# Dense value sums for two of ten expert units, and a third unit's gathered sum drawn out over two stages

### Which function is being tuned?

```python
idx = jnp.take_along_axis(cand_i, best_pos, axis=-1)      # 8 heads x 16 picks of 16384 experts, for each token
g = jax.nn.softmax(best_s, axis=-1)
ue = u[idx]
ve = v[idx]
a = jax.nn.gelu(jnp.einsum('nd,nhkd->nhk', xb, ue))
return jnp.einsum('nhk,nhkd->nd', g * a, ve)
```

### What was edited?

For units 7 and 8 no `v` rows are gathered. Instead the kernel reads all 16384 `v` rows of layer 1 once, as 128 chunks of 128 rows (512 KB each, by SyncE's queue into five slots), and multiplies each chunk by two dense tables of weights, one for each unit: 128 rows of the chunk x 128 tokens, two matmuls of 128x512 for each unit and chunk. A table is built token by token: VectorE compares the row number within its chunk of each of the token's 128 picks with 0 to 127 (`marks`, four tokens at a time), compares the number of its chunk with 0 to 127 and multiplies by the pick's weight (`blocks`, one token at a time), TensorE multiplies the two, and ScalarE copies the result from PSUM into the table. Unit 7's table is built in stage 8, unit 8's in stage 9, each woven between the score reductions of that stage; the chunks are summed in stage 9 after both. Unit 6's gathered sum, which had stage 7, now has 12 of its 32 steps in stage 7 and 20 in stage 8. The `u` ring is four slots in stage 9, and five in stage 8, where it had eight in both. Several semaphores are merged under one name.

```diff
-U_RINGS = [4] + [5] * 7 + [8] * 2
+U_RINGS = [4] + [5] * 8 + [4]
-ALONE = UNITS - 3
+ALONE = UNITS - 1
+SHARED = (UNITS - 3, UNITS - 2)
+DRAWN = UNITS - 4
+DRAWN_FIRST = 12
+CHUNK_SLOTS = 5
...
+        tables = [[A[:, 14368:14368 + 128 * 128]], [A[:, 4096:4096 + 128 * 80], A[:, 35616:35616 + 128 * 48]]]
+        marks = [A[:, at:at + 512] for at in (30752, 31264)]
+        blocks = [x for x in (A[:, 31776:32288], A[:, 32288:32800], G[:, 0:512], G[:, 512:1024])]
+        chunk_slot = [A[:, 33568:34592], A[:, 34592:35616], xt[PT], xt[0], G_mix]
+        Y_shared = [P[:, 6:8, :], P[:, 0:2, :]]
...
+        def values_of(stage):
+
+            if stage == DRAWN + 1:
+                return DRAWN, 0, DRAWN_FIRST
+            if stage == DRAWN + 2:
+                return DRAWN, DRAWN_FIRST, STRIDE
+            if stage - 1 in SHARED:
+                return stage - 1, 0, 0
+            return stage - 1, 0, STRIDE
...
+            for c in range(NKEYS):
+                slot, last = c % CHUNK_SLOTS, UNITS - 1
+                if c >= CHUNK_SLOTS:
+                    sp.wait_ge(sem("chunks_summed"), c - CHUNK_SLOTS + 1)
...
+                else:
+                    sp.wait_ge(sem("picks_spread"), 64)
+                load(chunk_slot[slot], a["uv1"].rearrange("(c p) (x n) -> c x p n", p=128, x=2)[c, 1], f"chunk{slot}_loaded")
...
+            def fill_table(x):
+
+                pe.wait_ge(sem("scores_copied"), UNITS)
+                for g in range(32 * x, 32 * x + 32):
+                    pe.wait_ge(sem("rows_marked"), g + 1)
+                    pe.wait_ge(sem("blocks_weighed"), g + 1)
+                    if g >= 2:
+                        pe.wait_ge(sem("table_copied"), g - 1)
+                    for q in range(4):
+                        at = slice(128 * q, 128 * q + 128)
+                        ins = pe.matmul(P[:, 2 + g % 2, at], marks[g % 2][:, at], blocks[g % 4][:, at], start=True, stop=True, skip_group_check=True)
+                    ins.then_inc(sem("picks_spread"), 1)
+                    yield
+
+            def sum_chunks():
+
+                pe.wait_ge(sem("table_copied"), 64)
+                pe.wait_ge(sem("experts_added"), DRAWN + 1)
+                pe.wait_ge(sem("expertsT_ready"), UNITS)
+                for c in range(NKEYS):
+                    slot = c % CHUNK_SLOTS
+                    pe.wait_ge(sem(f"chunk{slot}_loaded"), 16 * (c // CHUNK_SLOTS + 1))
+                    for x in range(2):
+                        table = tables[x][0][:, c, :] if c < tables[x][0].shape[1] else tables[x][1][:, c - tables[x][0].shape[1], :]
+                        for b in range(2):
+                            ins = pe.matmul(Y_shared[x][:, b, :], table, chunk_slot[slot][:, 512 * b:512 * b + 512],
+                                            start=(c == 0), stop=(c == NKEYS - 1), skip_group_check=True)
+                    ins.then_inc(sem("chunks_summed"), 1)
...
+            def copy_table(g):
+
+                x, turn = g // 32, g % 32
+                act.wait_ge(sem("picks_spread"), g + 1)
+                src = P[:, 2 + g % 2, :].rearrange("p (n a) -> p a n", n=4)
+                lo = 0
+                for part in tables[x]:
+                    ins = act.copy(part[:, :, 4 * turn:4 * turn + 4], src[:, lo:lo + part.shape[1], :])
+                    lo += part.shape[1]
+                ins.then_inc(sem("table_copied"), 1)
...
+            def weigh_blocks(x):
+
+                for n in range(128):
+                    g, q = 32 * x + n // 4, n % 4
+                    if q == 0:
+                        if g >= 2:
+                            dve.wait_ge(sem("picks_spread"), g - 1)
+                        dve.tensor_tensor(marks[g % 2].rearrange("p (n b) -> p n b", n=4), bc(numbers.unsqueeze(1), [128, 4, NKEYS]),
+                                          bc(row_of[x][:, n - n % 4:n - n % 4 + 4].unsqueeze(2), [128, 4, NKEYS]), ALU.is_equal).then_inc(sem("rows_marked"), 1)
+                    ins = dve.tensor_scalar(blocks[g % 4][:, 128 * q:128 * q + 128], numbers, block_of[x][:, n:n + 1], weightT[:, n:n + 1],
+                                            ALU.is_equal, ALU.mult)
+                    if q == 3:
+                        ins.then_inc(sem("blocks_weighed"), 1)
+                    yield
...
+                        if stage == UNITS - 2 and e >= 40:
+                            pull(blocks_of_unit, 2)
+                        elif stage == UNITS - 1 and e >= 4:
+                            pull(blocks_of_unit, 4)
...
             weigh(*place(UNITS - 1))
+            add_experts(*place(SHARED[0]))
             spread_weights(*place(UNITS - 1))
-            add_experts(*place(UNITS - 2))
+            add_experts(*place(SHARED[1]))
...
-                if u == UNITS - 1 and i >= LAST_SLOTS:
+                if u == UNITS - 1 and i < V_SLOTS:
+                    pool.wait_ge(sem("chunks_summed"), C * (i + 1))
+                elif u == UNITS - 1 and i >= LAST_SLOTS:
                     pool.wait_ge(sem("values_added"), added_at(u) + (i - LAST_SLOTS) // together(u) + 1)
```

More of the change, by code:

```diff
@@ L120, in matrix @@
             return A[:, at:at + c * n].rearrange("p (c n) -> p c n", c=c)
[L123 removed]
+        u_slot = [A[:, at:at + D] for at in (0, D, 2 * D, 3 * D, 33568)]
         v_slot = [A[:, D * b:D * (b + 1)] for b in range(4, 4 + V_SLOTS)]
[L125 to L126 removed]
+        spreads = [A[:, at:at + 2080] for at in (12288, 30752)]
         w_pq = matrix(14368, D, C)
@@ L332, in added_at, with pieces_spread, spread_of, weightT_of @@
         def added_at(u, rows=0):
-            return sum(ROWS[ORDER[i % TILES]] // together(i) for i in range(u)) + (rows // together(u) if rows else 0)
+            return sum(ROWS[ORDER[i % TILES]] // together(i) for i in range(u) if i not in SHARED) + (rows // together(u) if rows else 0)
         def v_at(u):
-            return sum(ROWS[ORDER[i % TILES]] for i in range(u))
+            return sum(ROWS[ORDER[i % TILES]] for i in range(u) if i not in SHARED)
+        def pieces_spread(u):
+            return 4 * sum(i not in SHARED for i in range(u))
+        def spread_of(u):
+            return spreads[u == UNITS - 1]
+        def weightT_of(u):
+            return drawn_weightT if u == DRAWN else weightT
+        def values_of(stage):
[6 more added lines that the diff above has]
+            return stage - 1, 0, STRIDE
         def row_slot(u, i):
@@ L583, in _ @@
             rows_of_selection()
-            load(o["bk_s"][0:PAST - DEC, :], a["past_k"][DEC:PAST, :], "kept_past_stored")
-            load(o["bv_s"][0:PAST - DEC, :], a["past_v"][DEC:PAST, :], "kept_past_stored")
+            load(o["bk_s"][0:PAST - DEC, :], a["past_k"][DEC:PAST, :], "y_stored")
+            load(o["bv_s"][0:PAST - DEC, :], a["past_v"][DEC:PAST, :], "y_stored")
             for u in range(1, UNITS):
@@ L623, in _, with store_result @@
             gate_row(G_ffn, "ffn1", 0, "ffn_gate_loaded")
-            for k, t in enumerate(ORDER):
+            def store_result(k):
+                t = ORDER[k]
                 sp.wait_ge(sem("experts_added"), unit(1, k) + 1)
                 load(o["y_p"][rows_of(t), :] if t < PT else o["y_s"], xt[t][0:ROWS[t], :], "y_stored")
-            sp.wait_ge(sem("y_stored"), 16 * TILES)
-            sp.wait_ge(sem("kept_past_stored"), 32)
+            sp.wait_ge(sem("y_stored"), 32)
+            store_result(0)
+            for c in range(NKEYS):
+                slot, last = c % CHUNK_SLOTS, UNITS - 1
+                if c >= CHUNK_SLOTS:
+                    sp.wait_ge(sem("chunks_summed"), c - CHUNK_SLOTS + 1)
+                elif slot == 0:
+                    sp.wait_ge(sem("dots_done"), u_at(last))
+                elif slot == 1:
+                    sp.wait_ge(sem("row_placed"), last - PLACED + 1)
+                    sp.wait_ge(sem("dots_done"), u_at(last) + 4)
+                elif slot == 2:
+                    sp.wait_ge(sem("y_stored"), 32 + 16)
+                elif slot == 3:
+                    store_result(1)
+                    sp.wait_ge(sem("y_stored"), 32 + 16 * 2)
+                else:
+                    sp.wait_ge(sem("picks_spread"), 64)
+                load(chunk_slot[slot], a["uv1"].rearrange("(c p) (x n) -> c x p n", p=128, x=2)[c, 1], f"chunk{slot}_loaded")
+            for k in range(2, TILES):
+                store_result(k)
+            sp.wait_ge(sem("y_stored"), 32 + 16 * TILES)
         @block.tensor
@@ L846, in attention @@
                 if layer == 1:
-                    for name in ("bkT_copied", "bqT_copied", "bv_copied"):
-                        pe.wait_ge(sem(name), k + 1)
+                    pe.wait_ge(sem("bT_copied"), 2 * k + 2)
+                    pe.wait_ge(sem("bv_copied"), k + 1)
                 for i in range(HEADS + 3):
@@ L1007, in add_values @@
                             w = STRIDE * ((m * js + j) % WINDOW) + STRIDE - 1 - m
```

(101 more changed lines are left out.)

97 lines of the change are left out of this document (55 added, 42 removed).

### What does the profiler show before the change?

One profiled execution on the slowest core, in us unless ns is written; L12 is line 12 of the kernel. 1 busy time (PEld: TensorE's weight loads), 2 busy tenths in 40 slices (PEclk: granted clock), 3 DMA queues, 4 the chain that ended last, 5 costly groups with the idle time before them and its releaser, 6 DMA issues.

```text
span 3909.6 us, 31780 instructions
## 1 busy us (share of the span) xinstructions
PE 2609.5 (67%) x9649; PEld 955.0 (24%) x9649; DVE 2331.7 (60%) x5876; ACT 525.4 (13%) x1288; POOL 2248.2 (58%) x2374
## 2 busy tenths in 40 slices
PE   6878673765555464656466666766656787777799
PEld 2344440332222111222122232222213221111122
DVE  2227688795766457655763565786567567744410
ACT  2234420111110101110011011111101100000000
POOL 1111436656666646665666566456665677777766
PEclk8789876877687786678677878977868899999999
DMA  8845888999999999999999999999999999999999
GB/s 338 321 143 166 300 271 299 387 343 395 403 401 408 415 416 395 397 410 413 406 404 356 406 398 400 407 397 400 414 415 412 392 415 415 415 415 415 416 405 374
DMA packets 482008, 1475.82 MB, mean 377 GB/s; under 512 B 59008, under 2 KB 135344, under 8 KB 481168
## 3 DMA queue, kind: packets, MB, share of 16 engines
q0 software_dynamic: 347792, 1268.25, 82.5%
q1 hardware_dynamic: 108464, 193.49, 13.4%
q10 hardware_dynamic: 25584, 12.06, 1.1%
HBM read 1448.97 MB, written 26.21 MB: 377 GB/s over the span
## 4 chain that ended last, share of the span: by engine, by line
DMA 41%; POOL 18%; PE 17%; DVE 14%; issue 9%; ACT 1%; SPq 0%; ACTq 0%; DVEq 0%; POOLq 0%
DMA A<-in_uv,A 38%; POOL A L2068 9%; POOL A L2088 9%; PE P L1008 8%; DVE A L1889 7%; PE P L916 2%; PE P L726 1%; PE P L663 1%; PE P L745 1%; DVE A L1775 1%; DVE A L1778 1%; PE P L878 1%; DVE A L1777 1%; PE P L700 1%; PE P L693 1%
## 5 line engine op out<-in xcount | busy, mean ns | idle before, releaser
L1008 PE MATMUL P<-A 128*32 128x512 f32 x4608 | 1313.5, 808 | 981.0 <-DMA A<-in_uv,A 952.6
L1889 DVE CUSTOM_DVE_ANT_0 A<-P,A 128x1024 f32<-128x1024 f32 x1052 | 1281.2, 1224 | 999.2 <-DMA A<-in_uv,A 990.1
L2068 POOL DMA_INDIRECT A<-in_uv,A x1152 | 1110.9, 964 | 730.7 <-DVE A L1889 477.5
L2088 POOL DMA_INDIRECT A<-in_uv,A x1152 | 1091.8, 948 | 566.3 <-issue 297.0
L1008 PEld LDWEIGHTS P<-A 128*32 128x32 f32 x4608 | 268.2, 132 | 1829.3 <-issue 1409.6
L1027 PE MATMUL P<-A 128*128 128x512 f32 (+1 forms) x480 | 231.9, 623 | 23.5 <-DMA A<-in_w_kv 15.7
L878 PE MATMUL P<-A 128*128 128x128 f32 (+2 forms) x832 | 151.5, 316 | 79.4 <-DVE A L1738 78.6
L916 PE MATMUL P<-A 128*128 128x512 f32 (+1 forms) x320 | 168.0, 664 | 15.3 <-DMA A<-in_w_oB 9.2
L865 PE MATMUL P<-A 96*64 96x320 f32 (+9 forms) x320 | 151.4, 575 | 27.8 <-DMA A<-kBp_scratch 15.1
L892 PE MATMUL P<-A 128*64 128x128 f32 (+2 forms) x832 | 135.4, 299 | 35.5 <-ACT A L1371 34.9
L878 PEld LDWEIGHTS P<-A 128*128 128x128 f32 (+2 forms) x832 | 120.1, 211 | 144.4 <-DVE A L1738 100.3
(11 more groups left out here) (190 smaller groups left out, 2138.8 us busy)
## 6 DMA issues: line engine op xcount, KB each, us to landing
A<-in_ada_w POOLq DMA_DIRECT2D x28, 2048.0 KB, 9.7
A<-in_w_kv SPq DMA_DIRECT2D x80, 512.0 KB, 8.7
A<-in_uv,A POOLq DMA_INDIRECT x2304, 10.2
A<-in_w_oA SPq DMA_DIRECT2D x40, 512.0 KB, 7.1
A<-in_w_q SPq DMA_DIRECT2D x40, 512.0 KB, 7.9
A<-in_w_oB SPq DMA_DIRECT2D x40, 512.0 KB, 9.8
A<-in_p_w_q SPq DMA_DIRECT2D x2, 4096.0 KB, 16.2
A<-in_p_w_q SPq DMA_DIRECT2D x8, 512.0 KB, 5.4
```

Source lines behind the costliest of these rows:

```text
L1008: ins = pe.matmul(Y[32 * j:32 * j + 32, b, :], spread[:, w:w + STRIDE], row[:, 512 * b:512 * b + 512], start=(m == 0), stop=(m == STRIDE - ...
L1889: dve.tensor_tensor_reduce(u_slot[b], row, u_slot[b], 1.0, 0.0, ALU.mult, ALU.add, dots[u % 2][:, j:j + 1]).then_inc(sem("dots_done"), 1)
L2068: pool.indirect_dma_start(u_slot[b], None, table, bass.IndirectOffsetOnAxis(ap=expert[u % 2][:, j:j + 1], axis=0)).then_inc(sem(u_gathered ...
L2088: pool.indirect_dma_start(row, None, table, bass.IndirectOffsetOnAxis(ap=expertT[u % 3][:, n:n + 1], axis=0)).then_inc(sem(name), 16)
```

### How fast was the old version?

| | before |
|---|---|
| median of 3 runs | 3907.62 us (3903.35 to 3914.67) |
| the profiled execution's own time | 3911.45 us |
| its span in the profile | 3909.6 us |
| TensorE matmul busy | 2609.5 us, 67% |
| VectorE busy | 2331.7 us, 60% |
| GpSimd busy | 2248.2 us, 58% |
| ScalarE busy | 525.4 us, 13% |
| moved by DMA | 1475.82 MB, mean 377 GB/s |
| share of the gathers' queue (software_dynamic) | 1268.25 MB, 82.5% |
| chain that ended last | DMA 41%, GpSimd 18%, TensorE 17%, VectorE 14% |

### What was expected?

The prediction took gathers (DMA) to bound the kernel from stage 7 on. Stages 7 to 10 summed 240 + 295 + 410 + 161 = 1106 against 1185 us, 79 less; with a few given back, 3838 us, range 3780 to 3900.

### Faster or slower?

The kernel now needs 4.5% more time.

| | before | after |
|---|---|---|
| median | 3906.02 us (3901.96 to 3914.67, 8 runs) | 4081.3 us (4072.67 to 4091.94, 8 runs) |
| ratio | | 1.0447, 95% interval 1.0432 to 1.0463 |
| span of the profiled execution | 3909.6 us | 4084.4 us |
| moved by DMA | 1475.82 MB, mean 377 GB/s | 1408.80 MB, mean 345 GB/s |

The change made the kernel 175 us slower, though it moves 67 MB less. The page of after shows where to look: its 40 slices of 102 us, in tenths, of TensorE's busy share, its granted clock and the DMA share.

A forecast was written before the change was run, and what follows sets the result against it.

The forecast's parts named there:

- the price of a matmul: Stage 9, chunk sums on TensorE: a matmul of 128x512 costs 0.535 us, from (3144.7 - 3128.1)/31.
- just under: Stage 9: 512 matmuls take TensorE 274 us, slightly less than the 290 us of DMA for 92 gathers and 128 chunks.
- the forecast for stage 9: Stage 9: 120 us of opening, then 290 us of gathers and chunks sharing the DMA, 410 us in all.
- The way to a loss that the prediction named: Stage 9: unhidden weight loads make a chunk cost TensorE about 4 x 0.78 us; stage 520, kernel about 3940 us; slower 0.11.
- 295 was forecast: Stage 8: 208 gathers take 275 us, VectorE has 224 + 62 us, with small waits 295 us.
- 240 was forecast: Stage 7: 128 + 48 gathers take 232 us, with 218 us of VectorE work beside them; 240 us.
- priced a stage at 338 us and 256 gathers: Full stage before: 256 gathers of 512 KB in 338 us, so 1.32 us for one gather.
- the 1185 us that the prediction set its sum against: Stages 7 to 10 before: 1185 us, against a forecast sum of 1106 us after, 79 less.
- The gathers were the bound before: From stage 7 on, before: DMA share 1.02 to 1.03 in stages 7 to 9 and 0.98 in stage 10.
- a table was to cost VectorE 62 us: Stages 8 and 9: 64 marks at 0.69 us and 256 blocks at 0.31 us, 62 us for each unit.
- 120 forecast: Opening of stage 9: 36 score reductions at 1.22 us, 62 us of table work, about 14 us of small steps; 120 us.
- 161 forecast: Stage 10: starts with about 12 rows already there, so 116 x 1.32 + 8 = 161 us.

The follow-up runs named there:

- narrow comparisons: Against the changed kernel, in 28 of 32 four-token groups of each table the comparisons work on 8 of 128 columns; 4042.91 us, ratio 1.0353 to before.

### Why was the prediction wrong?

The forecast was 3838 us, 68 less than before; the kernel took 4081 us, 175 more. Only the last four stages differ: unit 7's table is built in stage 8, unit 8's in the opening of stage 9, then the 128 chunks are multiplied by both, and stage 10 sums unit 9.

**The main cause.** The dense sums are 512 float32 matmuls of 128x128 weights over 512 columns. TensorE needs 441 us for them at the full granted clock, the 2.4 GHz level, and they cannot start until both tables are finished, 102 us into stage 9. The gathers that could run beside them last another 200 us; for the remaining 240 us DMA is at half its share (0.50, 167 GB/s). With one of the two tables multiplied, everything else equal, the stretch fell from 441 to 303 us and the kernel to 3938 us (1.0083 of before). With the matmuls kept and 123 of 128 chunk loads gone it stayed at 4081 us. So 138 to 143 of the 175 us, by the stretch or by the whole kernel, are time that TensorE takes beyond what the transfers of the stretch need.

**The step that failed: the price of a matmul.** The prediction took 0.535 us for one, from 32 records of the same shape between 3128.1 and 3144.7 us, called the sums 274 us and so "just under" the 290 us of DMA. But that line of the code issues 16 matmuls (eight weight tiles for each of two halves), not 32: a float32 matmul leaves two records. And the two halves do not stand together: value sums lie between them and stretch the mean. The last 15 records of the first half, by themselves:

```profile
L950 PE MATMUL P<-A x15: 592/592/592, 3128.6 to 3134.6; 128*128 128x512 f32 x15
```

Its records came every 0.429 us, so 0.858 us for a matmul at a granted clock of 1.00; the chunks showed 0.861, the same price. The page of before said so too, in its 4608 records of the value sums where the units' loops issue 2304. With 0.861 in the sum the forecast for stage 9 would have been 120 + 441 us, and the total about 3990 us: slower. The way to a loss that the prediction named, weight loads that are not hidden behind the matmuls, had the right size for stage 9 by luck (520 us; it took 543), since its reason was not there: under the chunks each weight load took 190 ns and was over 239 ns before the matmul that used it began. The table matmuls of the opening say the same: with 128 columns at half the clock they came every 0.427 us, half of 0.858, as a quarter of the columns at half the clock would, with nothing left for the weights.

The Trainium skill, FP8 and Floating Point Precision, section TensorE Precision Notes, says that true FP32 takes four passes through the array. The trace agrees: 0.861 us at 2.4 GHz is 2066 cycles for 512 columns, four for each.

**What the dense matmuls replaced cost TensorE as much, but lay under the gathers.** 512 matmuls of 128x32 weights went and 512 of 128x128 came. The old ones of units 7 and 8 were done row by row, as each gathered row landed. In stages 8 and 9 of before (groups of TensorE's instructions from 3082.4 and from 3411.8 us; busy us and mean ns stand behind the first bar, the engine's idle time before them behind the second):

```profile
L1008 PE MATMUL P<-A 128*32 128x512 f32 x524 | 233.6, 626 | 80.5 <-DMA A<-in_uv,A 76.7 <-DVE X L1945 3.7
L1008 PE MATMUL P<-A 128*32 128x512 f32 x512 | 241.1, 612 | 83.2 <-DMA A<-in_uv,A 78.5 <-DVE X L1945 4.7
```

That is 475 us of TensorE's time, against 441 for the dense sums. But it was spread over 655 us in which DMA was full (1.02 and 1.03), so that the transfers and not TensorE set the length of the stages; the dense sums stand in one piece behind both tables.

Sums of this kind can be quicker, though those of units 7 and 8 were not: unit 6's are issued four rows together, each to its own 32 partitions of the result. In stage 8 of after, eight of them (16 records, four row groups times two halves) took 3.64 us, 0.455 us each for 512 columns, while just behind them four table matmuls of 128 columns took 1.66 to 2.02 us, or 0.42 to 0.51 us for a quarter of the columns: about four times as fast per column. The Trainium skill, TensorE: Matmul & The Clock Gate, section Why this matters for your kernels, says that matmuls with few output rows run at once when each writes its own 32 partitions; this row agrees.

**Stage 8: 375 us where 295 was forecast.** The prediction added VectorE's times (224 + 62 us) and a little waiting. VectorE was busy 271 us, so that sum was nearly right; the waiting was not. TensorE did its work in the order of the code: table groups stand behind sums that wait for gathered rows (185 us of waits), VectorE's marks wait for TensorE (69 us), the next score reduction stands behind the marks, and GpSimd's next gathers, value rows among them, wait for the reduction to free a slot (127 us). DMA idled at 0.80. With unit 6's sum put back whole into stage 7, the comparisons unchanged, stage 8 took 283 us. That run gained the kernel nothing measurable (1.0439 against 1.0447 of before, intervals overlapping), because stage 7 then took its 396 us again and stage 8 was held by VectorE. The run also took 80 gathers out of stage 8. Their transfers alone are not the reason, since all 109 MB of the stage are 265 us at 412 GB/s, but the loop itself is read from the waits. How much of the hole comes from the five `u` slots, where before had eight in stage 8, or from TensorE's granted clock of 0.60 there, was not tried; in stage 7, with five slots and no tables, GpSimd waited 118 us in the same way and DMA stayed at 1.00.

**Stage 7: 312 us where 240 was forecast.** The prediction priced a stage at 338 us and 256 gathers. The borders show that before's stage 7 took 397 us: beside its gathers it loads weights, 28.58 MB by SyncE's queue. The change leaves these loads there, and the prediction had no term for them: 28.58 MB are 69 us at 412 GB/s. Stage 7 did fall, by 84 us, but from a higher floor. The base was short too, since windows of 338 us were taken for stages: the 1185 us that the prediction set its sum against, from 2724 us on, are 1224 us from the true border of stage 7.

**The balance.** At before's 412 GB/s, the 67 MB less from stage 7 on are 162 us saved. Against that, the time that each stretch took beyond its bytes at that rate: 18 us in stage 7 (121 MB), 110 in stage 8 (109 MB), 47 in the opening of stage 9 (23 MB), 154 in the chunks (118 MB), 15 in stage 10 (62 MB), 344 together; before, the four stages have 9. That is 335 - 162 = 173 us slower. The sum must come out so, since it only divides up the measured times; it says where the time lies. It also says why one table alone is not enough: it takes the 154 down to 16 and leaves the kernel still 0.8% slower, since the rest, above all the holes in stage 8 and in the opening, remains. Which order of tables and sums would close those was not tried.

**What was right.** The gathers were the bound before (DMA share 0.97 to 1.03 in the four stages); a table was to cost VectorE 62 us and cost 59 (in both, 44 us of busy time for the marks and 74 for the blocks); the opening took 102 us (120 forecast), stage 10 167 us (161 forecast).

### What carries over to other kernels?

Before pricing an instruction by the distance of its records, count the records against what the loop in the code issues, and see that nothing else lies between them; here two records for each float32 matmul, and other work in the middle of the stretch, turned 0.86 us into 0.535 and a forecast of a loss into one of a gain. Bytes taken from a kernel that is bound by DMA are time saved only where the engine that does the replacing work still fits under what is left of the transfers: price that engine in the very stretch where its work can run, after the last thing it must wait for. Here TensorE had as much to do before, and only the place of the work made it the bound. And when a producer and a consumer on different engines, each working in the order of its code, are woven into a stream of gathers, add up the loop around the engines, not each engine's work: here 271 us of VectorE work took 375.

### What did the runs show of the hardware?

A comparison with two operations and two scalars of each partition (tensor_scalar) took a median 284 ns when 112 of 128 had 8 columns, against 344 ns with 128 columns: a sixteenth of the columns took five sixths of the time.

In the opening of stage 9 TensorE was granted 0.50, the 1.2 GHz level, while it did eight records in 2.05 us and then stood some 0.73 us until VectorE had finished the next blocks; under the chunks, without waits, it had 1.00. With narrow comparisons the opening began at 0.50 too. Then the blocks were ready in time and 32 records came one behind another without a wait; in the last eight of them the clock rose, and the next eight took 1.13 us (start, us, what):

```profile
3369.84 2.05 PE L1081 MATMUL P<-G,A 128*128 128x128 f32 x8 [0.73 <-issue]
...
3374.93 4.07 PE L1081 MATMUL P<-A 128*128 128x128 f32 x16
3378.98 1.27 PE L1081 MATMUL P<-G,A 128*128 128x128 f32 x8
3381.00 1.13 PE L1081 MATMUL P<-G,A 128*128 128x128 f32 x8 [0.75 <-issue]
```

With waits of some 0.89 us between such groups it fell back more than once and rose again; the mean of that opening was 0.76. The clock is not what shortened it from 102 to 79 us: VectorE was busy 99 of the 102 us and 77 of the 79. The Trainium skill, TensorE: Matmul & The Clock Gate, section Part 1: The HAM clock gate, says that the clock is at the lower level by default and that activity releases it; these rows agree.
